# Decoder step on eight cores: x and the first slab in one tile, other order of the first loads, eleven ring slots

**Profiler page.** One profiled execution on the slowest core, in us unless ns is written; L12 is line 12 of the kernel. 1 busy time (PEld: TensorE's weight loads), 2 busy tenths in 40 slices (PEclk: granted clock), 3 DMA queues, 4 the chain that ended last, 5 costly groups with the idle time before them and its releaser, 6 DMA issues. The chain is left out here.

```text
span 276.5 us, 5475 instructions; the slowest of 8 cores (274.7 to 276.5 us)
## 1 busy us (share of the span) xinstructions
PE 254.3 (92%) x2033; PEld 232.4 (84%) x2033; DVE 216.2 (78%) x438; ACT 163.9 (59%) x326; POOL 52.5 (19%) x98
## 2 busy tenths in 40 slices
PE   6799999999999996999999999999899499999970
PEld 5699998888779984996599899989898399999970
DVE  0149999998196999868747998797988989995955
ACT  0224442335796853976837595687878756676422
POOL 0016700000210303400123850121111000000323
PEclk9999999999999999999999999999999869999995
DMA  6999999853968660999759998799999999950002
GB/s 143 265 327 333 333 337 306 269 160 100 303 215 224 216 225 0 303 280 342 241 172 318 319 344 292 197 301 330 309 316 336 306 270 302 337 198 0 4 0 78
DMA packets 19242, 66.71 MB, mean 241 GB/s; under 512 B 2152, under 2 KB 3816, under 8 KB 18832
## 3 DMA queue, kind: packets, MB, share of 16 engines
q1 hardware_dynamic: 19072, 66.05, 75.6%
q10 hardware_dynamic: 144, 0.32, 0.3%
HBM read 65.37 MB, written 0.99 MB: 240 GB/s over the span
## 5 line engine op out<-in xcount | busy, mean ns | idle before, releaser
L1215 DVE SCALAR_TENSOR_TENSOR w_low<-ring,w_high 128x1024 f16<-128x1024 f32 x58 | 71.0, 1249 | 6.5 <-ACT w_high L850 6.3
L850 ACT ACTIVATE w_high<-ring 128x1024 fp32r<-128x1024 f32 x66 | 67.4, 1049 | 14.6 <-PE bank L510 8.4
L506 PE MATMUL bank<-hidden,w_high 128*128 128x264 f32 x256 | 38.6, 301 | 3.9 <-DVE hidden L1522 3.5
L506 PE MATMUL bank<-tokens_b,w_high 128*128 128x264 f32 x240 | 38.6, 298 | 3.1 <-DVE tokens_b L1404 2.5
L506 PEld LDWEIGHTS bank<-hidden,w_high 128*128 128x128 f32 x256 | 34.2, 198 | 4.8 <-DVE hidden L1522 4.0
L1256 DVE SCALAR_TENSOR_TENSOR conv_sum<-conv_in,par,conv_sum 128x162 f32<-128x162 f32 x99 | 35.9, 422 | 0.5
L506 PEld LDWEIGHTS bank<-tokens_b,w_high 128*128 128x128 f32 x240 | 31.7, 189 | 4.2 <-issue 4.1
L433 PE MATMUL bank<-x,ring 128*128 128x162 f32 (+1 forms) x192 | 31.2, 328 | 3.3 <-DMA ring<-slabs_in 3.3
L433 PEld LDWEIGHTS bank<-x,ring 128*128 128x128 f32 x192 | 30.1, 214 | 4.5 <-DMA x<-xT_in 2.0
L444 PE MATMUL bank<-mem,ring 128*128 128x256 f32 x128 | 27.8, 379 | 0.0
L444 PEld LDWEIGHTS bank<-mem,ring 128*128 128x128 f32 x128 | 24.3, 190 | 3.3
(11 more groups left out here) (165 smaller groups left out, 437.7 us busy)
## 6 DMA issues: line engine op xcount, KB each, us to landing
ring<-slabs_in SPq DMA_DIRECT2D x91, 512.0 KB, 9.0
kT<-slabs_in SPq DMA_DIRECT2D x10, 512.0 KB, 7.6
v<-slabs_in SPq DMA_DIRECT2D x10, 512.0 KB, 7.4
late_slabs<-slabs_in SPq DMA_DIRECT2D x4, 512.0 KB, 5.4
mem<-memT_in SPq DMA_DIRECT2D x1, 1024.0 KB, 13.7
sample_k<-dec_k_in SPq DMA_DIRECT2D x1, 1024.0 KB, 7.3
sample_v<-dec_v_in SPq DMA_DIRECT2D x1, 1024.0 KB, 9.8
yT_res<-z SPq DMA_DIRECT2D x4, 132.0 KB, 1.9
```

Of the source, the lines that this page charges most:

```text
L506: return pe.matmul(ps(name)[:, 0:2 * T], block_of(high_slot(n), k % NB), t[0][:, k].rearrange("p s n -> p (s n)"), start=start, stop=stop)
L850: act.activation(high_slot(n), slab_at(n), ACT.Copy, scale=1.0 if n in VALUES else UP).then_inc(sem("w_high_done"), 1)
L1215: stt(low_slot(n), slab_at(n), UP, high_slot(n).bitcast(f32), ALU.mult, ALU.subtract)\
```

**Starting point.**

- time, median of 3 runs: 278.67 us (278.61 to 280.88)
- the profiled execution's own time: 278.29 us
- its span on the slowest core (core 7): 276.5 us (all cores 274.7 to 276.5)
- TensorE busy: 254.3 us, 92%
- VectorE busy: 216.2 us, 78%
- ScalarE busy: 163.9 us, 59%
- GpSimd busy: 52.5 us, 19%
- moved by DMA: 66.71 MB, mean 241 GB/s

**Reference program.**

```python
h = x @ w_in + b_in                       # 1024 -> 1536
a, g, p = split(h)                        # conv value, conv gate, pool input
u = a * sigmoid(g)
conv: depthwise, causal, width 31 over [state | u], group norm, swish
pool: trailing means over 2/4/8/16 positions of [state | p], minus p, a linear map per group
x = LN1(alpha * x + concat(conv, pool) @ w_out)
k, v = mem @ xk_w, mem @ xv_w             # 256 memory tokens
x = LN2(alpha * x + CrossAttn(x, k, v))
x = LN3(alpha * x + relu(x @ w1 + b1) ** 2 @ w2 + b2)
```

**Patch.**

- x and the first slab share one tile, `first_in`: for each of the eight blocks, 162 columns of x and then that block's 128 columns of the slab. The input is laid out like that in memory, and three transfers (blocks 0-1, 2-4, 5-7) replace six. The tile lies where `v_low` is written later.
- The old states stand behind the parameters in one tile and come in one transfer, loaded behind slab 1; before, parameters came ahead of slab 1 and states behind it.
- The memory is loaded behind all twelve slabs of the first stage; before, it came behind slab 4.
- The room that x had goes to an eleventh ring slot. Slab 0 no longer takes a slot, and the slots of the others shift by one.

```diff
-RING = 10
+RING = 11
+FIRST_SLAB = RING + 8
-SLOT = [n % RING for n in range(N_BEFORE_H)]
+SLOT = [FIRST_SLAB] + [n % RING for n in range(N_BEFORE_H - 1)]
-TURN = [n % RING for n in range(N_BEFORE_H, N_BEFORE_H + RING)] + list(KV_SLOTS)
+TURN = [(n - 1) % RING for n in range(N_BEFORE_H, N_BEFORE_H + RING)] + list(KV_SLOTS)
...
-    x = at("x", [P, NB, TX], f32)
-    par = at("par", [P, NPAR], f32)
+    par = at("par", [P, NPAR + CB * CTX + PB * PCTX], f32)
...
-    old_states = at("old_states", [P, CB * CTX + PB * PCTX], f32, first + 38912 + 4 * NSTATES)
+    first_in = at("first_in", [P, NB, TX + P], f32, first + 24576)
...
+    x, old_states = first_in[:, :, 0:TX], par[:, NPAR:]
...
         for part, blocks in enumerate(FIRST_PARTS):
-            once(x[:, blocks], xT[:, blocks], f"x_in{part}")
-            columns = slice(blocks.start * P, blocks.stop * P)
-            once(ring[:, 0, columns], slabs[0][:, columns], "slab_in0" if blocks.stop == NB else f"slab0_in{part}")
+            once(first_in[:, blocks], first_rows[:, blocks], f"first_in{part}")
+        load(1)
         once(par[:], params, "params_in")
-        load(1)
-        once(old_states[:], states_in, "states_in")
-        for n in range(2, 5):
+        for n in range(2, N_IN):
             load(n)
         once(mem[:], memT, "mem_in")
-        for n in range(5, 8):
-            load(n)
-        for n in range(8, S_OF["V0.0"]):
+        for n in range(N_IN, S_OF["V0.0"]):
             load(n)
...
                 if k == blocks.start:
-                    pe.wait_ge(sem(f"x_in{part}"), 16)
-                    pe.wait_ge(*arrived(0) if blocks.stop == NB else (sem(f"slab0_in{part}"), 16))
+                    pe.wait_ge(sem(f"first_in{part}"), 16)
...
-        pool.wait_ge(sem("states_in"), 16)
+        pool.wait_ge(sem("params_in"), 16)
...
-            "xT": feature_major(tokens),
+            "first_rows": np.concatenate([feature_major(tokens), slabs[0].reshape(P, NB, P)], axis=2),
```

More of the change, by code:

```diff
@@ L150, with decoder_step @@
 STATES_IN = {"conv_state": slice(0, CB * CTX), "pool_state": slice(CB * CTX, CB * CTX + PB * PCTX)}
-def decoder_step(nc, xT, memT, slabs, pool_w, params, consts, group_rows, states_in, dec_k, dec_v,
+def decoder_step(nc, first_rows, memT, slabs, pool_w, params, consts, group_rows, dec_k, dec_v,
                  yT, v_out, states_out):
@@ L273, in slab_at @@
     def slab_at(n):
+        if n == 0:
+            return first_in[:, :, TX:]
         if SLOT[n] < RING:
@@ L326, in block_of @@
     def block_of(slab, k):
-        return slab[:, k * P:(k + 1) * P]
+        return slab[:, k] if len(slab.shape) == 3 else slab[:, k * P:(k + 1) * P]
     def spread(ap, n):
@@ L1224, in _ @@
         for part in range(len(FIRST_PARTS)):
-            dve.wait_ge(sem(f"x_in{part}"), 16)
+            dve.wait_ge(sem(f"first_in{part}"), 16)
         ts(carry[:], x[:, :, CTX:TX], ALPHA, None, ALU.mult).then_inc(sem("carry_1"), 1)
@@ L1607 @@
         own = {
-            "xT": feature_major(tokens),
+            "first_rows": np.concatenate([feature_major(tokens), slabs[0].reshape(P, NB, P)], axis=2),
             "memT": feature_major(np.roll(np.asarray(mem_prompt)[0], -c * MEM_OUT, axis=0)),
-            "params": np.concatenate(cols, axis=1),
-            "states_in": np.concatenate([feature_major(state_conv[0][c]).reshape(P, -1), feature_major(state_pool[0][c]).reshape(P, -1)], axis=1),
+            "params": np.concatenate(cols + [feature_major(state_conv[0][c]).reshape(P, -1), feature_major(state_pool[0][c]).reshape(P, -1)], axis=1),
             "dec_k": np.asarray(cache_mem_k[0][c]).reshape(NMEM, NB, P).transpose(2, 1, 0),
```

**Forecast.** TensorE waits for the first transfers, then runs 26 us without a gap from 12.75 us, and that start sets everything behind it. The sum: 278.7 - 2.75 (second slab) - 0.3 (not explained) = 275.6 us, range 273.0 to 278.2.

**Outcome.** Faster: a run takes 0.76% less time than it did.

Compared with the kernel before, the changed kernel takes 0.9924 of the time, interval 0.9902 to 0.9945: by the 278.67 us before, 276.6 us. The medians of all executions are 279.25 us before and 277.49 us after. In a second comparison on one chip the ratio was 0.9934 (0.9883 to 0.9986). The change is faster by 0.8%, 2.1 us, inside the range and within 1%; the sum of the forecast had 3.1 us. In some executions cores run at a granted clock of 0.81 from about 20 us on and end some 17 us later: the ratios, and all spans and starts given here, leave them out, and of the first four experiments, where it was so on cores 2 to 7, only cores 0 and 1 are read beyond that time.

A forecast was written before the change was run, and what follows sets the result against it.

The forecast's parts named there:

- The second slab at 10.0 us, 2.75 us gained: TensorE's start: second slab's products begin near 10.0 us, with 1.7 MB ahead moved at 270 GB/s; 2.75 us gained.
- Fewer gaps, the higher rate up to 2 us sooner: TensorE's first slabs: fewer gaps may bring its higher record rate earlier, up to 2 us more.
- Everything behind moves along: Behind TensorE's long stretch from 12.75 us: its start sets everything after; VectorE and ScalarE move with the same products.
- the later stall: VectorE's 3.5 us in two waits for hidden; it may swallow or add half a microsecond.
- another 0.3 us: Taken off in the sum, 278.7 - 2.75 - 0.3 = 275.6 us; no place in the kernel is stated for it.
- The rival, memory too late: Pieces stay slow, memory lands after the first products end: 3 us wait, less 1 us gained, 281 us; slower 0.05.
- The eleventh slot: The slab ring: an eleventh slot allows deeper prefetch, but the later stall is VectorE's; no separate gain was given.

The follow-up runs named there:

- the first four experiments: Tile alone and order alone against the kernel before; ten slots and held-back transfers against the changed kernel; spans of cores 0 and 1: 274.7, 273.4, 273.0, 272.9 us.

**Why the prediction held, and which of its terms were off.**

**The main cause.** The change saves 2.1 us (ratio 0.9924), nearly all of it in the first stage: on average of the eight cores the products with the memory start at 35.66 us instead of 37.74, and the time from there to the end stays at 237.9 us (237.8 before). Half of it is less waiting, since the second slab lands at 10.98 us instead of 12.30: TensorE's waits for transfers in that stretch fall from 3.66 to 2.62 us, and 0.82 of these 1.04 us is the wait for the second slab, 0.93 before and 0.11 after. The rest, 2.08 - 1.04 = 1.04 us, is the same products run faster: TensorE's busy time at the lower clock, 1.2 GHz, falls from 7.24 to 5.30 us, and the same work takes half as long at 2.4 GHz, which makes 0.97 us.

**Which part does it.** On one chip the interleaved tile alone took 0.45 us off the mean span of a core, the order of the loads alone 0.90, the whole change 1.86, each difference to 0.15 to 0.2 us. Both parts count and they add roughly. The whole exceeds the sum by 0.5 us, which is not clear of the noise. With the tile alone TensorE waits 0.42 us on average at the first slabs behind the memory, against 0.05 and 0.23 us in two traces of the kernel before, and moving the memory behind all twelve slabs takes that wait away; that this makes up the excess was not tried by itself.

**The second slab at 10.0 us, 2.75 us gained: the term that was mis-sized.** The forecast had the second slab's products start at 10.0 us on core 7 instead of 12.75. They start at 10.90 there, and on average of the eight cores at 11.21 us, where the kernel before had 12.35: 1.15 us gained. Two errors made it. First, the estimate took 270 GB/s for the first transfers, between the rates of the start and of later; from 2 to 9 us core 7 moved this after the change, and 192 GB/s before it:

```profile
2.00:9.00 7.00, 4.56 (x21) 3.92 (x20) 0.00 (x0) 0.00 (x0) 0.00 (x0) 0.98 0.93 229
```

The rate was a fifth higher; 270 would have been two fifths. By 9.1 us, when the third piece is used, core 7 had moved 1.66 MB for pieces that hold 1.19 MB: later transfers already ran beside it. The Trainium skill says in "DMA: Bandwidth & Descriptors", section "Queues, rings and completion order", that completion is not first in, first out per issuing engine. No run here shows that: in the traces before and after the change the first sixteen transfers all landed in order of issue, and only their data overlap. What delays the third piece stays open: with the parameters and the slabs from the third on held back until the second piece had landed it was started on at 9.0 us against 9.1, but the second slab was not held, and 1.68 MB instead of 1.77 had moved by then. Second, the forecast read the first pieces from core 7, which had the latest third piece of all: started on at 10.30 us there, 9.63 on average of the eight cores. After the change this average is 9.41. The third piece came hardly sooner, and the second slab, now in time, stood behind 1.8 more microseconds of the first slab's own records.

**Fewer gaps, the higher rate up to 2 us sooner: right, but left out of the sum, and worth about 1 us.** Before the change the windows of core 7 show a granted clock of 1.00 while only 5 to 6 records stand in a window of 1 us. Its trace has no clock record before 17.53 us, where it rises, and a window without a record shows 1.00. Core 1 of the same execution of the kernel before has records and shows what that stretch is, by its windows (busy us and records of PE, PEld, DVE, ACT, POOL; then granted clock, DMA share, GB/s):

```profile
12.00:13.00 1.00, 0.00 (x0) 0.00 (x0) 0.00 (x0) 0.33 (x1) 0.00 (x0) 0.50 0.95 311
16.00:17.00 1.00, 1.00 (x5) 1.00 (x5) 0.00 (x0) 0.00 (x0) 0.00 (x0) 0.50 1.04 340
19.00:20.00 1.00, 1.00 (x9) 1.00 (x8) 0.93 (x3) 1.00 (x3) 0.21 (x1) 1.00 0.94 299
```

Five records in a window belong to the granted clock of 0.50, the 1.2 GHz level, and nine to 1.00, 2.4 GHz. Such counts take in records that only reach into the window, so they are no rates, as the forecast read them: at 2.4 GHz 112 records without a gap took 14.9 us, 7.5 per us, and at 1.2 GHz the sixteen of the second slab took 4.5 us on core 7, 3.6 per us. Ahead of the slow stretch core 1's TensorE had waited 1.07, 2.17 and 2.39 us:

```profile
6.43 1.06 PE L433 MATMUL bank<-x,ring 128*128 128x162 f32 x6 [1.07 <-DMA ring<-slabs_in]
9.67 1.06 PE L433 MATMUL bank<-x,ring 128*128 128x162 f32 x6 [2.17 <-DMA ring<-slabs_in]
13.12 26.27 PE L433 MATMUL bank<-x,ring 128*128 128x162 f32 x176 [2.39 <-DMA ring<-slabs_in]
```

Six records of a piece took 1.06 us at the upper level; at the lower one they take 1.96 to 1.99. So the clock had risen, at 4.7 us, was lost at 11.5 us, over the waits, and came back at 18.4 us in the stretch without gaps; shorter waits bring that stretch sooner. On average of the eight cores the first window of 1 us with 8 or more records begins at 13.0 us instead of 16.0. After the change core 5 waits once, 2.35 us ahead of the third piece, and has its clock back at 13 us (granted clock 0.57, then 1.00):

```profile
12.00:13.00 1.00, 1.00 (x6) 1.00 (x5) 0.00 (x0) 1.00 (x1) 0.24 (x2) 0.57 0.95 299
13.00:14.00 1.00, 1.00 (x10) 1.00 (x9) 0.00 (x0) 0.48 (x2) 0.00 (x0) 1.00 0.89 311
```

Not every wait costs the clock: core 3 after the change waits 1.40, 0.72 and 0.51 us and stays at 1.00 from 6.25 us on. The Trainium skill warns in "TensorE: Matmul & The Clock Gate", section "Seeing it yourself", that the clock events of a trn2 trace have been seen to be unreliable. The traces here show no such case: on core 7 the record at 17.53 us and the rise from 6 records in a window to 9 fall together.

**Everything behind moves along: right.** The time from the products with the memory to the end changed by 0.14 us, and the later stall, 3.5 us in two waits for the feed-forward's hidden values, is to the tenth what it was. The sum of the forecast takes another 0.3 us off the time, beside the second slab's 2.75, without saying for what; they were not gained.

**The rival, memory too late: did not come.** The forecast gave the case in which the memory, now loaded behind twelve slabs, lands after the first products end and TensorE waits. On the eight cores the memory landed at 29.7 to 33.5 us and was asked for at 34.1 to 38.3. The forecast had near 30. The margin was 3 us at the least.

**The eleventh slot.** It can act only behind the first slabs, and there no time is gained. With ten slots the second product ended at 14.8 us, the same as with eleven, and the gain was there; a few tenths of a microsecond behind it stay open.

**Right range, low centre, and some luck in it.** 276.6 us by the ratio lies between 273.0 and 278.2; the centre, 275.6, was 1 us too low. In the mean of the cores the second slab's 2.75 us came out as 1.15, the 0.3 us did not come, and the higher rate, which the sum left at nothing, gave about 0.9 us behind the second slab's start and so hid more than half of the first error. The outcome, within 1%, had been given 0.43, and more than 1% faster 0.52. Beside that the time is that of the slowest core: in the profiled executions the mean core gained 1.95 us and the slowest 0.8 (276.5 to 275.7), since one core of eight started its third piece only at 11.37 us.

**What to carry to other kernels.**

Read the start of a kernel on all cores before a gap of one core goes into a sum; here the third piece's start scattered over three microseconds, and the profiled core was the extreme. Where TensorE waits in its first microseconds, the wait can cost twice: as idle time, and as products run at half the clock afterwards (here 1.0 us each); count records, not only the granted clock, where a window holds no clock record. Put what the next product needs ahead of everything else in the load order, and when the start moves forward look for the large transfer that the earlier products may now run into: with the tile alone five of eight cores waited behind the memory's megabyte, before one.

**What the runs showed of the hardware.**

As far as the records show, TensorE began the program at the lower clock: on all eight cores of the kernel before the first clock record of the trace is a rise to 1.00, at 4.0 to 17.5 us. On three of them (0, 6 and 7) it comes only at 16.8, 13.6 and 17.5 us; until then windows without a wait show 4 to 6 records, and later 9 or 10. And the first transfers were slow in both kernels: core 7 moved 185 GB/s over the first 12 us with six short-rowed transfers, 209 with three, and 336 to 338 from 24 to 36 us.
